# Sixteen gate tiles between the all-row key and value tiles in a hybrid decoder step

## The chip, the cores and the metric

One Trainium2 chip, all 8 cores, one launch. Each core takes every eighth row of the prompt (64 rows) and one of the eight sample rows, and has no exchange with the others. The metric is the device time in microseconds of the slowest core.

## The reference

One layer of a decoder, for a prompt of 512 tokens and 8 sample rows with a past of 2048 tokens, all in fp32, model width 1024:

```python
xn = rmsnorm(h, norm_g)
parts = split(xn @ w_in, (512,)*6 + (768,)*3 + (1024,)*3)
gates = [sigmoid(parts[9 + i] + b_gate[i]) for i in range(3)]
y_a = (gate_b * conv3(gate_c * h_in)) @ w_branch_conv
y_b = stick_breaking(q, k, v) @ w_branch_sb       # 8 heads, all earlier keys
y_c = dilated_attention(qd, kd, vd) @ w_branch_dil  # 3 groups of 4 heads, windows 128, 512, 2048
h = h + (gates[0] * y_a + gates[1] * y_b + gates[2] * y_c) @ w_out
h = h + square(relu(rmsnorm(h, g) @ w_up)) @ w_down
y = rmsnorm(h, g_final)
```

The new keys, values, window caches and convolution states are outputs too. The sample row's past keys and values are gathered from a paged pool.

## The kernel before

**Tiles.** All weights, 78 MB, stream once through each core. They are cut into 148 tiles of 1024 x 128 numbers (0.5 MB), listed in `TILES` in the order in which TensorE takes them; SyncE loads them in pairs (`load_pair`) into a ring of 6 pairs, and a pair's place is free when both its tiles are done (`tile_done`). A tile has a kind, a chunk and the k blocks that it holds. Kinds `sk`, `sv` and chunk 0 of `dk`, `dv` are needed for all 512 rows on every core (the all-row tiles, four each, 16 in all); every other kind is needed only for the core's own rows (66 with the sample row and a pad), which are the stationary side, and its weights the moving one. `sq` and `dq` are own queries, `dk` 1 and `dv` 1 the own keys and values of the third dilated group (width `REST` = 256), `cc`, `ch`, `cb` the convolution's inputs (transposed, 8 tiles of 3 x 66 and 4 of 66 columns), `g0`, `g1`, `g2` the three gates in two chunks of 512 columns, four tiles each: 24 gate tiles. Then come the branches `c`, `a`, `b`, then `out`, `up`, `down`.

**Precision.** A tile's weights are split in two parts: ScalarE rounds them (`make_high`, tile `whi`), VectorE subtracts (`make_low`, tile `rlow`, in place in the ring), and TensorE does three matmuls for each block (`three`, L1363). K blocks 6 and 7 of own tiles are not split (`WHOLE`); they are read straight from the ring against `xw` in one fp32 matmul. `make_high` runs three to four tiles ahead, `make_low` three tiles (`AHEAD_LOW`). For an all-row tile `make_low` is preceded by `sample_product`, the sample row's product done by VectorE.

**Order.** Each engine walks over the same tile numbers u. In its step u it handles the tile's work (rounding ahead, remainder ahead, taking a finished chunk from its bank) and then the stages that `STAGES` lists for u: a number is the tile after which TensorE does the stage, .5 means in the middle of an all-row tile. The stages are the attention's steps, in a hand-written order: `sz` the logits of one pair of heads (stick-breaking), on which ScalarE runs a softplus of four instructions (`softplus_rest`) and VectorE a scan (`stick_sums`); `dz` the sample row's logits by page group, `do` its values; `tdq`, `tdk`, `dvs` turns; `lx`, `lt`, `lo`, `sl`, `slt`, `slo` the dilated softmax; `split_*` the branches' inputs. Engines run in order, so that a stage that waits holds the rounding or the remainders behind it. The tile names in the rows: `psp`, `pw` belong to the softplus and its scan, `lg` to the dilated softmax, `slog` to that of the sample row, `mtmp`, `mix`, `mixs` to the sum of the gated branches.

**Gates before the change.** Tiles 42 to 65, behind the convolution's (30 to 41). VectorE scales each finished chunk, adds the bias row `brow` and writes it to `gate_in` (in `take`); ScalarE takes the tanh one step later into `tg` (`gate`). Gate 0's first tanh brings the load of a table set, and the last tanh is followed by the load of the former one. `brow` shares memory with the rows' slots, so that SyncE loads it only after tile 29, the last all-row tile; bias, xtok and vwin come there too. kwin, sbias and selhd are loaded by ScalarE's queue early on.

**GpSimd** gathers the sample's pages in eight groups (`chunk`; each after the group two before it has been used, `kv_used`) and copies the window caches from DRAM to DRAM (`copy_pieces`, with the tile number that each copy waits for).

## Time and profile before

| | us |
|---|---|
| median of 3 runs | 352.38 (351.07 to 352.85) |
| the profiled execution | 354.55 |
| its span on core 6, the slowest | 352.7 (cores: 347.0 to 352.7) |
| TensorE busy | 339.3 (96%) |
| VectorE busy | 238.8 (68%) |
| ScalarE busy | 186.5 (53%) |
| GpSimd busy | 48.0 (14%) |
| DMA | 98.10 MB, mean 278 GB/s |

The rows are those of core 6, unless another is named. Times in rows start at the first instruction of the span. PE is TensorE's matmul side, PEld its weight loads, DVE VectorE, ACT ScalarE, POOL GpSimd, SPq SyncE's queue. The ends of matmuls are modelled and overlap the next start, so that the pace is read from start to start, and idle times of PE come out somewhat short.

### The profile page before, as it was taken

To read this page: it belongs to the slowest core of one execution; us is meant where nothing else is said; L and a number is where in the kernel's file an instruction comes from. 1 tells how busy PE (TensorE), PEld (TensorE's weight loads), DVE (VectorE), ACT (ScalarE), POOL (GpSimd) and SP (SyncE) were. 2 spreads that over 40 slices of the span, in tenths; PEclk is the share of its full clock that TensorE was granted. 3 is DMA by queue.
4 is the path that set the end of the run, shared out by engine and by line. 5 is a ranking of instruction groups with operands and counts; after the bars stand their busy time and mean duration, and the time that the engine had idled before them with its cause. 6 is when DMAs were issued, how large, how long until landed. Compare 5 with 4: busy or idle time off the path is not lost.

```text
span 352.7 us, 4922 instructions; the slowest of 8 cores (347.0 to 352.7 us)
## 1 busy us (share of the span) xinstructions
PE 339.3 (96%) x1869; PEld 238.7 (68%) x1869; DVE 238.8 (68%) x325; ACT 186.5 (53%) x287; POOL 48.0 (14%) x62
## 2 busy tenths in 40 slices
PE   7799999999999999999998999989999999999993
PEld 7677767777989888899744664544455554446983
DVE  0589694358859662576979567897777775766562
ACT  2679443455474452455159555743576655554631
POOL 3007401457310273100000000000000000000000
PEclk9699999999999999999999999999999999999999
DMA  7999796776996579889999879999999999999901
GB/s 191 334 330 333 248 262 242 207 248 180 264 330 214 164 242 303 235 229 258 329 337 321 248 259 332 328 335 317 352 350 347 337 338 347 338 332 334 370 28 32
DMA packets 18077, 98.10 MB, mean 278 GB/s; under 512 B 2923, under 2 KB 3255, under 8 KB 8693
## 3 DMA queue, kind: packets, MB, share of 16 engines
q1 hardware_dynamic: 13685, 83.38, 72.0%
q0 software_dynamic: 3776, 13.89, 13.1%
q10 hardware_dynamic: 592, 0.51, 0.6%
q8 instruction: 15, 0.25, 0.3%
q14 instruction: 9, 0.07, 0.1%
HBM read 96.82 MB, written 6.44 MB: 293 GB/s over the span
## 4 chain that ended last, share of the span: by engine, by line
PE 78%; DVE 8%; DMA 7%; issue 3%; ACT 3%; DVEq 0%; ACTq 0%
PE bankM L1363 45%; PE bankB L1363 25%; DMA ring<-in_w_dram 7%; DVE rlow L993 4%; PE bankR L1363 3%; PE bankZ L1363 3%; ACT whi L670 1%; PE bankB L1366 1%; PE bankR L1366 1%; DVE mtmp L996 1%; DVE mix L993 1%; DVE h L993 1%; ACT L891 0%; ACT lg L837 0%; DVE lg L996 0%
## 5 line engine op out<-in xcount | busy, mean ns | idle before, releaser
L993 DVE TENSOR_TENSOR rlow<-ring,whi 128x1024 fp32r<-128x1024 f32 (+1 forms) x120 | 139.2, 1180 | 44.4 <-ACT whi L670 43.4
L670 ACT ACTIVATE whi<-ring 128x1024 fp32r<-128x1024 f32 (+1 forms) x120 | 117.7, 1017 | 39.1 <-DMA ring<-in_w_dram 30.5
L1363 PE MATMUL bankM<-whi,xm 128*66 128x512 f32 (+1 forms) x132 | 41.9, 380 | 0.3 <-DVE rlow L993 0.3
L1363 PE MATMUL bankM<-whi,hgs 128*66 128x512 f32 x96 | 35.4, 422 | 0.1
L1363 PE MATMUL bankM<-whi,hids 128*66 128x256 f32 (+1 forms) x144 | 35.1, 332 | 0.0
L1363 PE MATMUL bankB<-xsh,whi 128*128 128x512 f32 (+1 forms) x64 | 25.9, 405 | 3.0 <-DVE xsl L996 3.0
L1363 PEld LDWEIGHTS bankM<-whi,xm 128*66 128x66 f32 x132 | 17.8, 136 | 12.7 <-issue 2.6
L1363 PE MATMUL bankB<-whi,xsh 128*128 128x256 f32 (+1 forms) x72 | 26.3, 365 | 0.0
L610 POOL DMA_INDIRECT kv<-in_kpool_dram,offs x16 | 19.2, 1199 | 46.5 <-DVE offs L1079 22.5
L1363 PE MATMUL bankB<-xsl,whi 128*128 128x512 f32 (+1 forms) x64 | 24.9, 389 | 0.0
L1363 PE MATMUL bankB<-whi,xsl 128*128 128x256 f32 (+1 forms) x72 | 24.8, 344 | 0.0
L1363 PE MATMUL bankB<-rlow,xsh 128*128 128x256 f32 (+1 forms) x72 | 24.7, 344 | 0.0
L1363 PE MATMUL bankB<-xsh,rlow 128*128 128x512 f32 (+1 forms) x64 | 24.7, 386 | 0.0
L1363 PE MATMUL bankM<-rlow,xm 128*66 128x512 f32 (+1 forms) x66 | 23.8, 361 | 0.0
L1363 PE MATMUL bankM<-rlow,hids 128*66 128x256 f32 (+1 forms) x72 | 22.9, 318 | 0.0
L1363 PEld LDWEIGHTS bankM<-whi,hids 128*66 128x66 f32 x144 | 18.8, 137 | 5.5 <-issue 0.9
L1363 PE MATMUL bankM<-xm,whi 128*128 128x396 f32 (+1 forms) x72 | 21.1, 356 | 0.0
L610 POOL DMA_INDIRECT kv<-in_vpool_dram,offs x16 | 18.4, 1148 | 17.6 <-PE bankZ L1363 13.6
L1363 PEld LDWEIGHTS bankM<-whi,hgs 128*66 128x66 f32 x96 | 13.2, 137 | 10.7 <-issue 2.6
L1363 PE MATMUL bankM<-rlow,hgs 128*66 128x512 f32 x48 | 18.8, 393 | 0.0
L1363 PE MATMUL bankM<-ring,xw 128*66 128x512 f32 (+1 forms) x44 | 18.3, 537 | 0.0
L1363 PE MATMUL bankM<-xm,rlow 128*128 128x198 f32 (+1 forms) x72 | 17.6, 250 | 0.0
(268 smaller groups left out, 556.5 us busy)
## 6 DMA issues: line engine op xcount, KB each, us to landing
ring<-in_w_dram SPq DMA_DIRECT2D x73, 1024.0 KB, 8.0
xr<-in_x_dram SPq DMA_DIRECT2D x8, 257.0 KB, 10.2
out_win_k_dram<-in_win_k_dram POOLq DMA_DIRECT2D x3, 534.0 KB, 6.6
out_win_v_dram<-in_win_v_dram POOLq DMA_DIRECT2D x3, 534.0 KB, 8.1
ring<-in_w_dram SPq DMA_DIRECT2D x2, 512.0 KB, 7.4
brow<-in_bgate_dram SPq DMA_DIRECT2D x3, 264.0 KB
bias<-in_bias_dram SPq DMA_DIRECT2D x1, 704.0 KB, 16.9
out_win_k_dram<-in_win_k_dram POOLq DMA_DIRECT2D x1, 445.0 KB, 8.1
```

The costliest lines, as they stand in the source:

```text
L610: nc.gpsimd.indirect_dma_start(out=kv[:, n % 2, j, :], out_offset=None, in_=x["kpool" if n < 4 else "vpool"], in_offset=bass.IndirectOffse ...
L670: return nc.scalar.activation(out, in_, ACT.Copy, **kw)
L993: return nc.vector.tensor_tensor(out, a, b, op)
L996: return nc.vector.scalar_tensor_tensor(out, a, scalar, b, op0, op1)
L1363: return nc.tensor.matmul(out, lhsT, rhs, start=start, stop=stop, **kw)
L1366: return nc.tensor.transpose(out, in_, ident[0:rows, 0:rows])
```

## The change

The tile order: two own tiles follow after each all-row tile of `sv`, `dk` and `dv`, where one did before (the last tile of `dv` has none). They are the four tiles of `dq` 0 and the four of `g0` 0 in the `sv` stage, `g0` 1 and `g1` 0 in the `dk` stage, `g1` 1 and the two of `dq` 1 in the `dv` stage. `dk` 1 and `dv` 1 follow behind the last all-row tile, which is now tile 41 (29 before). The convolution's tiles are 46 to 57, `g2` keeps 58 to 65, and from tile 66 on all is as before. `STAGES` is rewritten: the stick-breaking steps keep to all-row tiles, one every three tiles, and the dilated softmax runs from 49 to 62 (41 to 58 before).

The gates: their sums are made in place over the bias rows, in `gates` (two gates, memory of its own) and `last_gate`. The bias rows of `g0` and `g1` are loaded at pair 8, that of `g2` behind the last all-row tile. The tanh of the first four chunks is taken at stages 60 to 63 (`gate`), in place; that of `g2` as before. `gate_in`, `tg` and `brow` go. kwin, sbias and selhd move from ScalarE's queue to SyncE's, behind the last all-row tile. GpSimd's copies get new tile numbers.

```diff
     cut(_kind, 0, KC)
 
 REST = NG * GH * HD - COLS
-for _kind, _own in (("sv", [("dq", 0, COLS, k) for k in range(0, KC, 2)]),
-                    ("dk", [("dq", 1, REST, 0), ("dq", 1, REST, 4), ("dk", 1, REST, 0), ("dk", 1, REST, 4)]),
-                    ("dv", [("dv", 1, REST, 0), ("dv", 1, REST, 4)])):
+BESIDE = {"sv": (("dq", 0, COLS), ("g0", 0, COLS)), "dk": (("g0", 1, COLS), ("g1", 0, COLS)),
+          "dv": (("g1", 1, COLS), ("dq", 1, REST))}
+for _kind, _chunks in BESIDE.items():
+    _own = [(kind, chunk, width, k) for kind, chunk, width in _chunks for k in range(0, KC, KC * P // width)]
     for _i, _k in enumerate(range(0, KC, 2)):
         cut(_kind, 0, KC, row_blocks=(_k,))
-        if _i < len(_own):
-            _own_kind, _chunk, _width, _own_k = _own[_i]
+        for _own_kind, _chunk, _width, _own_k in _own[2 * _i:2 * _i + 2]:
             cut(_own_kind, _chunk, KC, _width, (_own_k,))
+for _kind in ("dk", "dv"):
+    cut(_kind, 1, KC, REST)
 for _t in range(4):
     cut("cc", _t, KC, P)
     cut("ch", _t, KC, P)
 for _t in range(4):
     cut("cb", _t, KC, P)
-for _b in range(3):
-    for _n in range(2):
-        cut(f"g{_b}", _n, KC)
+for _n in range(2):
+    cut("g2", _n, KC)
...
 WARM_UP = 17
+GATE_BIAS_AT = 8
...
-STAGES = [(6, "ks", 0), (7, "ks_", 0), (7, "ok", 0), (13, "ks", 1), (13, "ks_", 1), (21, "ks", 2), (21, "ks_", 2), (25, "ok", 1),
-          (27, "ks", 3), (27, "ks_", 3)]
+STAGES = [(6, "ks", 0), (7, "ks_", 0), (7, "ok", 0), (18, "ks", 1), (18, "ks_", 1), (30, "ks", 2), (30, "ks_", 2), (32, "ok", 1),
+          (40, "ks", 3), (40, "ks_", 3)]
+STAGES += [(STAT_STEP + 0.5, "stat", 0), (8, "tq", 0), (11.5, "dz", 0), (11, "sz", 0), (14.5, "dz", 1), (14, "sz", 1),
+           (14, "pe", 0), (17.5, "dz", 2), (17, "st", 0), (17, "st_", 0), (17, "pe", 1), (17, "dz", 3), (20.5, "dz_", 0),
+           (20, "st", 1), (20, "st_", 1), (23.5, "so", 0), (23.5, "so_", 0), (23, "sz", 2), (26.5, "doff", 0),
+           (26.5, "doff_", 0), (26, "pe", 2), (29.5, "so", 1), (29.5, "so_", 1), (29, "dt", 0), (29, "dt_", 0),
+           (32.5, "sz", 3), (32, "st", 2), (32, "st_", 2), (32, "pe", 3), (32, "do", 0), (35.5, "so", 2), (35.5, "so_", 2),
+           (35, "st", 3), (35, "st_", 3), (35, "do", 1), (38.5, "so", 3), (38.5, "so_", 3), (38, "do", 2), (41, "do", 3),
+           (41, "do_", 0), (42, "dred", 0), (43, "dred_", 0)]
+STAGES += [(42, "tdq", 0), (43, "tdq_", 0), (43, "tdq", 1), (44, "tdq_", 1), (45, "tdk", 0), (46, "tdk_", 0), (47, "dvs", 0), (48, "dvs_", 0)]
+STAGES += [(49, "lx", 0), (50, "lx_", 0), (51, "lxe", 0), (50, "lx", 1), (51, "lx_", 1), (52, "ln", 0), (52, "lxe", 1), (53, "sl", 0),
+           (53, "ln", 1), (53, "lt", 0), (54, "lt_", 0), (54, "sl_", 0), (55, "sle", 0), (55, "lt", 1), (56, "lt_", 1), (56, "sln", 0),
+           (57, "slt", 0), (57, "lo", 0), (58, "slt_", 0), (58, "lo_", 0), (59, "slo", 0), (60, "slo_", 0), (61, "split_sb", 0),
+           (62, "split_dil", 0)]
+STAGES += [(60 + _n, "gate", _n) for _n in range(4)]
...
         later = place("later", [P, P])
-        selhd = place("selhd", [GH, 2, P])
         maskb = place("maskb", [P, S], BF16)
-        sbias = place("sbias", [GH, NG * (P + 1)])
-        kwin = place("kwin", [P, NG, 2, P])
-        pages = place("pages", [P, PAGES], I32)
-        pagef = place("pagef", [P, PAGES])
+        gates = place("gates", [W, 2, D])
...
-        tg = kv_of()("tg", [W, 3, D])
+        last_gate = kv_of()("last_gate", [W, D])
...
-        brow = [put(f"brow{b}", [W, D]) for b in range(2)]
-        put = slots_of()
-        put("ahead_of_bias2", [P, 10 + 2 * KC, 2, W])
-        brow.append(put("brow2", [W, D]))
+        sbias, selhd = put("sbias", [GH, NG * (P + 1)]), put("selhd", [GH, 2, P])
...
+        def gate_columns(b, cols):
+            return gates[:, b, cols] if b < 2 else last_gate[:, cols]
...
+                if n == GATE_BIAS_AT:
+                    for b in range(2):
+                        sp.dma_start(gates[:, b, :], x["bgate"][b]).then_inc(gate_bias_in[b], 16)
+                if n == KV_END // 2 + RING:
                     sp.wait_ge(tile_done, KV_END)
-                    for b in range(2):
-                        sp.dma_start(brow[b][:], x["bgate"][b]).then_inc(brow_in[b], 16)
                     sp.wait_ge(kv_used, 8)
                     sp.dma_start(xtok[:], x["xtok"]).then_inc(xtok_in, 16)
                     sp.dma_start(bias[:].rearrange("p a b -> p (a b)"), x["bias"]).then_inc(bias_in, 16)
+                    sp.dma_start(kwin[:], x["kwin"]).then_inc(kwin_in, 16)
+                    sp.dma_start(sbias[:], x["sbias"]).then_inc(sbias_in, 16)
                     sp.dma_start(vwin[:], x["vwin"]).then_inc(vwin_in, 16)
+                    sp.dma_start(selhd[:], x["selhd"]).then_inc(selhd_in, 16)
+                    await_bank(sp, "sz3")
+                    sp.wait_ge(own_k_made, 1)
+                    sp.dma_start(last_gate[:], x["bgate"][2]).then_inc(gate_bias_in[2], 16)
                 if n == FIRST["out", 0] // 2 + RING:
                     await_taken(sp, "slo")
                     await_taken(sp, "lo")
-                    sp.wait_ge(gate_made, 6)
                     sp.dma_start(gfin[:], x["gfin"]).then_inc(gfin_in, 16)
...
-                if n == LAST["ch", 3] // 2 + RING + 6:
-                    sp.wait_ge(bins_lo, 1)
-                    sp.wait_ge(conv_out, 32)
-                    sp.dma_start(brow[2][:], x["bgate"][2]).then_inc(brow_in[2], 16)
...
             chunk(1)
             copy_pieces(0, 2, 5)
             chunk(2)
-            copy_pieces(11)
+            copy_pieces(12)
             chunk(3)
             chunk(4)
-            copy_pieces(15)
+            copy_pieces(18)
             chunk(5)
-            copy_pieces(17, 19, 21, 23)
+            copy_pieces(20, 22, 24, 26, 28, 30)
             chunk(6)
+            copy_pieces(34)
             chunk(7)
-            copy_pieces(26, 28, 30, 32, 34)
+            copy_pieces(37, 40)
...
-            for name, dst in (("later", later), ("selhd", selhd), ("sbias", sbias)):
-                act.dma_start(dst[:], x[name]).then_inc(small_in, 16)
-            act.dma_start(kwin[:], x["kwin"]).then_inc(kwin_in, 16)
+            act.dma_start(later[:], x["later"]).then_inc(later_in, 16)
...
                 await_taken(act, (f"g{b}", n))
-                if (b, n) == (0, 0):
-                    act.wait_ge(v_out, 16)
-                nc.scalar.activation(tg[:, b, COLS * n:COLS * n + COLS], gate_in[:, n, :], ACT.Tanh, scale=0.5).then_inc(gate_made, 1)
+                part = gate_columns(b, slice(COLS * n, COLS * n + COLS))
+                nc.scalar.activation(part, part, ACT.Tanh, scale=0.5).then_inc(gate_made, 1)
...
-                elif gated[0:1] == "g":
-                    gate(int(gated[1]), gate_chunk)
+                elif gated == "g2":
+                    gate(2, gate_chunk)
...
                     b = int(kind[1])
-                    dve.wait_ge(brow_in[b], 16)
-                    if b:
-                        dve.wait_ge(gate_made, 2 * b + n - 1)
-                    stt(gate_in[:, n, :], await_chunk(dve, chunk)[0:W, :], rs[0:W, RC + 5:RC + 6], brow[b][:, COLS * n:COLS * n + COLS],
-                        ALU.mult, ALU.add).then_inc(taken(chunk), 1)
+                    dve.wait_ge(gate_bias_in[b], 16)
+                    part = gate_columns(b, slice(COLS * n, COLS * n + COLS))
+                    stt(part, await_chunk(dve, chunk)[0:W, :], rs[0:W, RC + 5:RC + 6], part, ALU.mult, ALU.add).then_inc(taken(chunk), 1)
...
-                    gate = tg[:, "abc".index(kind), cols]
+                    gate = gate_columns("abc".index(kind), cols)
...
             def sample_logits(_):
-                dve.wait_ge(small_in, 48)
+                dve.wait_ge(sbias_in, 16)
...
                 pe.wait_ge(dtot_made, 1)
-                pe.wait_ge(small_in, 48)
+                pe.wait_ge(later_in, 16)
...
                 pe.wait_ge(vwin_in, 16)
+                pe.wait_ge(selhd_in, 16)
```

## Rows read from the trace of the kernel before

**Rows 1.** Spans of the cores, with their mean granted TensorE clock: core 4 and core 6.
```profile
core 4: 349.9 us, clock 0.993
...
core 6: 352.7 us, clock 0.988
```

**Rows 2.** The page, part 4: shares of the chain that ended last, by engine.
```profile
PE 78%; DVE 8%; DMA 7%; issue 3%; ACT 3%; DVEq 0%; ACTq 0%
```

**Rows 3.** Core 6 by stage: stretch, length, PE, PEld, DVE, ACT, POOL busy, PEclk, DMA, GB/s.
```profile
40.00:142.00 102.00, 102.00 (x691) 80.47 (x693) 65.13 (x82) 48.29 (x81) 32.35 (x33) 1.00 0.78 240
...
172.00:222.00 50.00, 48.21 (x230) 27.74 (x229) 37.85 (x55) 29.09 (x44) 0.00 (x0) 1.00 0.92 305
```

**Rows 4.** PE in order of time, core 6, gates: start, us, line, operation, out<-in, count.
```profile
212.85 1.88 PE L1363 MATMUL bankM<-ring,xw 128*66 128x512 f32 x4
214.17 0.80 PE L1363 MATMUL bankM<-whi,xm 128*66 128x512 f32 x1
...
218.69 1.88 PE L1363 MATMUL bankM<-ring,xw 128*66 128x512 f32 x4
```

**Rows 5.** ACT in order of time, core 6, 160 to 224 us.
```profile
177.90 1.06 ACT L670 ACTIVATE whi<-ring 128x1024 fp32r<-128x1024 f32 x1 [8.80 <-DMA ring<-in_w_dram]
178.86 0.86 ACT L837 ACTIVATE lg<-lg,lstat 128x704 f32<-128x704 f32 x1
...
222.13 1.28 ACT L891 ACT_TABLE_LOAD   x1
```

**Rows 6.** PE in order of time, core 6, gates; in brackets idle before, and releaser.
```profile
178.05 1.88 PE L1363 MATMUL bankM<-ring,xw 128*66 128x512 f32 x4
180.27 0.45 PE L1363 MATMUL bankM<-whi,xm 128*66 128x512 f32 x1 [0.34 <-DVE rlow L993]
...
186.14 0.88 PE L1366 MATMUL bankB<-ident,lg 128*128 128x128 f32 x6 [1.03 <-DVE lg L1259]
...
190.98 0.44 PE L1366 MATMUL bankB<-ident,lg 128*128 128x128 f32 x2 [0.42 <-DVE slog L996]
```

**Rows 7.** PE's waits on core 4 from 170 to 222 us: us, times, longest.
```profile
PE bankB L1366 <- DVE lg L1259: 0.4, 1, 0.4
PE bankB L1366 <- DVE slog L996: 0.3, 1, 0.3
```

**Rows 8.** PE in order of time, core 6, behind the gates.
```profile
230.26 0.42 PE L1363 MATMUL bankM<-whi,bins 128*66 128x512 f32 x1 [1.05 <-DVE mtmp L996]
...
241.81 0.42 PE L1363 MATMUL bankM<-whi,mixs 128*66 128x512 f32 x1 [0.69 <-DVE mixs L996]
```

**Rows 9.** Instructions of tile gate_in: ns min/median/max, first and last start in us.
```profile
L996 DVE SCALAR_TENSOR_TENSOR gate_in<-bankM,rs,brow x6: 732/746/747, 186.0 to 220.7; 66x512 f32<-66x512 f32 x6
L889 ACT ACTIVATE tg<-gate_in x6: 613/632/632, 187.6 to 221.5; 66x512 f32<-66x512 f32 x6
```

**Rows 10.** The page, part 6: issue of the bias table, KB, us to landing.
```profile
bias<-in_bias_dram SPq DMA_DIRECT2D x1, 704.0 KB, 16.9
```

**Rows 11.** The chain that ended last, in order of time: start, us, what.
```profile
68.75 1.01 PE bankZ L1363 x32
...
83.35 1.01 PE bankZ L1363 x32
...
97.35 1.08 PE bankR L1363 x3
...
99.99 2.10 PE bankB L1363 x12
...
104.42 1.42 PE bankM L1363 x12
...
146.60 2.48 PE bankM L1363 x16
```

**Rows 12.** DVE in order of time, core 6, third softplus chain.
```profile
101.17 0.69 DVE L996 SCALAR_TENSOR_TENSOR psp<-pz,psp 128x512 f32<-128x512 f32 x1 [4.74 <-ACT psp L765]
...
103.77 1.53 DVE L996 SCALAR_TENSOR_TENSOR sample_sum_of<-ring,x_sample,sample_sum_of 128x512 f32<-128x512 f32 x2
105.33 1.22 DVE L993 TENSOR_TENSOR rlow<-ring,whi 128x1024 fp32r<-128x1024 f32 x1
```

More of the change, by code:

```diff
@@ L309, in decoder_step @@
         put = pages_of()
-        put("ahead_of_vwin", [P, 3 * D])
-        vwin = put("vwin", [P, NG, 2 * P])
+        put("ahead_of_kwin", [P, D + 2 * LW])
+        kwin, vwin = put("kwin", [P, NG, 2, P]), put("vwin", [P, NG, 2 * P])
         slots_of = region(2 * KC * S)
@@ L349, in decoder_step @@
         slog = put("slog", [GH, NG * (P + 1)])
-        gate_in = put("gate_in", [W, 2, COLS])
         put = stick_of()
@@ L374, in decoder_step @@
         xvar, xscr = put("xvar", [P, NRS - RC]), put("xscr", [P, NRS - RC])
+        pages, pagef = put("pages", [P, PAGES], I32), put("pagef", [P, PAGES])
         put = lg_of()
@@ L412, in decoder_step @@
         x_in = [sem(f"x_in{i}") for i in range(KC)]
-        cvec_in, mask_in, pages_in, small_in, bias_in = (sem(n) for n in ("cvec_in", "mask_in", "pages_in", "small_in", "bias_in"))
+        cvec_in, mask_in, pages_in, later_in, bias_in = (sem(n) for n in ("cvec_in", "mask_in", "pages_in", "later_in", "bias_in"))
         sample_summed, own_k_made, v_out = (sem(n) for n in ("sample_summed", "own_k_made", "v_out"))
@@ L424, in decoder_step @@
         rs_made, gate_made, xtok_in, gfin_in = (sem(n) for n in ("rs_made", "gate_made", "xtok_in", "gfin_in"))
-        brow_in = [sem(f"brow_in{b}") for b in range(3)]
+        gate_bias_in = [sem(f"gate_bias_in{b}") for b in range(3)]
+        sbias_in, selhd_in = sem("sbias_in"), sem("selhd_in")
         xroot_made = sem("xroot_made")
@@ L560, in _ @@
                     sp.dma_start(mask[:], x["mask"]).then_inc(mask_in, 16)
-                if n == KV_END // 2 + RING + 1:
+                if n == GATE_BIAS_AT:
+                    for b in range(2):
+                        sp.dma_start(gates[:, b, :], x["bgate"][b]).then_inc(gate_bias_in[b], 16)
+                if n == KV_END // 2 + RING:
                     sp.wait_ge(tile_done, KV_END)
-                    for b in range(2):
-                        sp.dma_start(brow[b][:], x["bgate"][b]).then_inc(brow_in[b], 16)
                     sp.wait_ge(kv_used, 8)
@@ L942, in _ @@
                           lt_=dilated_turned, lo_=dilated_out, slt_=sample_dilated_turned, split_sb=split_sb, split_dil=split_dil,
-                          split_conv=split_conv, tm_=mix_high, th_=h_high, tu_=hidden_high,
+                          split_conv=split_conv, gate=lambda i: gate(i // 2, i % 2), tm_=mix_high, th_=h_high, tu_=hidden_high,
                           hsq=lambda n: sum_squares(("out", n), hstat, hsq_made),
```

7 lines of the change are left out of this document (removed), and 5 rows, old and new, of the table STAGES.

## The prediction

> **What bounds the kernel now.** I read the cores first, then the shares of the chain that ended last, the engine times by stage, and only then single waits. The profiled execution took 354.55 us; its slowest core, core 6, spans 352.7 us [rows 1], so 1.85 us lie around the span. The median shown is 352.38 us, 2.2 us less; its slowest core spans about 350.5 us if the same lies around it. Core 4 spans 349.9 us [rows 1]. TensorE carries 78% of the chain, DMA 7% [rows 2]. By stages [rows 3]: from 40 to 142 us, where the all-row tiles are, TensorE has no idle time and the DMA engines are busy for 0.78 at 240 GB/s; from 172 to 222 us, where all 24 gate tiles are, DMA is at 0.92 and 305 GB/s and TensorE is idle for 1.8 us. So the traffic is uneven, and one expects a gate stage that is bound by DMA. But a gate chunk of four tiles, 2.1 MB, keeps TensorE for 5.84 us (212.85 to 218.69) [rows 4]: at 360 GB/s both would be done together. The ring ran dry at one place only: ScalarE waits 8.80 us for weights until 177.90 [rows 5]. TensorE then still has finished tiles ahead of it, and its own waits in the gate stage are 0.34, 1.03 and 0.42 us [rows 6].
>
> **The tiles that move.** Sixteen gate tiles go from the gate stage to the places between all-row tiles. Each is the same matmuls as before: 4 chunks x 5.84 = 23.4 us [rows 4] leave one stage and enter the other. Nothing is hidden by this, since TensorE is busy in both. The dk1 and dv1 tiles (four, 5.7 us) go behind the last all-row tile, dq1 stays ahead of it; their matmuls are the same too. What the change can win is only time in which TensorE stands still.
>
> **What it wins.** The ring refills while TensorE works on all-row tiles and convolution tiles (2.48 us each [rows 11], against 1.46 for a gate tile), and the loads of bias and windows meet that slow stage. So the dry place goes. On core 6 the whole-row tile that began at 178.05 kept TensorE until 180.27, 2.22 us, where the same group from 212.85 to 214.17 takes 1.32 [rows 4, 6]: 0.90 us. The turn of the softmax waits 1.03 us for VectorE's `lg`, whose exponential stood in ScalarE's queue behind the weights that came late [rows 5, 6]. The next turn waits 0.42 us for `slog`. In the new order this chain has convolution tiles between its first steps, so both go: 0.90 + 1.03 + 0.42 = 2.35 us. On core 4 the two turns wait 0.4 and 0.3 us and there is no third place [rows 7]: 0.7 us. The waits behind the gates stay: 1.05 us at 230.26 for `mtmp`, 0.69 us at 241.81 for `mixs` [rows 8]. The order of every engine is unchanged there; they hang on the last gate's tanh (0.63 us, at 221.5) and the table load behind it (1.28 us) [rows 5, 9], which stay where they are.
>
> **The steps at no cost.** Four tanh calls and the first table load move to steps 60 to 63. ScalarE has three roundings of 1.06 us besides: 2.5 + 1.3 + 3.2 = 7.0 us in 5.84 us of TensorE [rows 4, 5, 9]. It falls back by 1.2 us; weights are rounded three tiles (4.4 us) ahead and VectorE needs 1.2 us of that, so the lead covers it; without it 1.2 us would be due. The four sums of these gates (0.75 us each [rows 9]) and 12 remainders of 1.22 us [rows 12] enter the stage where VectorE is busy for 65.1 of 102 us [rows 3]; the four tiles that leave take 4 us with them: about 79 us in 119.7 us, enough on average. SyncE now issues kwin, sbias, selhd and a gate bias too, behind its wait for the last all-row tile, and the next weights stand behind them. Its added waits (`sz3`, the own keys) were over some ten tiles earlier. The ring is full at that point and lasts 12 tiles, some 27 us, so 5 us of issuing cost nothing. Bias is wanted some 15 us after its issue (two narrow tiles, four of convolution); if it again takes 16.9 us to land [rows 10], VectorE waits 2 us with three finished convolution tiles (7.4 us) ahead of TensorE: 0. On ScalarE's queue three issues fewer come at about 31 us, ahead of work that TensorE doesn't wait for: 0. The first two gate biases (0.5 MB behind pair 8) are ten tiles ahead of their use. GpSimd's window copies are spread over the longer stage; its gathers keep their place between the logits (rival C).
>
> **What it costs.** VectorE works in order, three tiles ahead of TensorE, and after stick-breaking logits it is held until ScalarE's softplus is done. The third set (`sz2`, the tile that gets number 23) stands in the trace at 97.35 us: VectorE is idle 4.74 us, scans from 101.17 and is free at 103.77, 6.42 us after the all-row tile's end [rows 11, 12]. Before the change it then owed the next all-row tile's sample product (1.53 us) and remainder (1.22 us), ready at 106.55, while TensorE reached that tile at about 106.6 (105.84 and 0.8 us of other work) [rows 11, 12]: just in time. Now it owes two gate remainders first (2 x 1.2), the sum of a gate (0.7), then those 2.75: 6.42 + 2.4 + 0.7 + 2.75 = 12.3 us. TensorE reaches this tile, number 29, after logits 1.08, two gate tiles 2.9, an all-row tile with the offset 4.43 (99.99 to 104.42) and two gate tiles 2.9 = 11.3 us [rows 4, 11]. So it waits 1.0 us. At the other four softplus chains a value tile of 5.6 us lies between, or the logits run in the middle of a tile, and I find 2 us and more of slack. The wait isn't in the trace: its bounds are 0 (VectorE's instructions overlap by some 0.1 us, and the old margin held) and five such waits, 5.0 us; I take 1.0, by the one row that is as tight.
>
> **The sum.** Core 6: 352.7 - 2.35 + 1.0 = 351.35 us of span, 353.2 with the 1.85 us around it, against 354.55: a gain of 1.35. Core 4: 349.9 - 0.7 + 1.0 = 350.2, a loss of 0.3. Core 6 stays the slowest. The median's slowest core lies between the two (350.5 us), so I take the middle of both: 0.55 us, 352.38 - 0.55 = 351.8 us. A measurement of this kernel can tell about 0.5%, 1.8 us, from no change. This case's own range: 350.5 to 353.2.
>
> **A rule that speaks for more.** The Trainium skill, Trace Analysis, section Optimization Strategy, says that where the most-contended engine changes over time, interleaving the regimes may make a kernel faster. By it this change would give what rival A gives. The trace agrees on the uneven traffic [rows 3]; the waits [rows 6, 7] show how little of it reaches TensorE.
>
> **Rivals.** (A) The stages even out and no new wait comes: 2.35 us won, and up to 1.74 us more if the waits behind the gates were due to late weights too [rows 8]. For it: DMA at 0.92 from 172 us on [rows 3]. Against: the wait at 230.26 is for VectorE. 352.38 - 2.35 = 350.0 us, down to 348.3. (B) Slower: VectorE's lead breaks after each of the five softplus chains, at the second all-row tile behind it. Price 5 x 1.0 us, less 0.7 to 2.35 won: 355.0 to 356.7 us. It decides once such a chain takes some 2 us more than in the row, for instance because ScalarE, with three roundings per all-row tile for two, comes later to the logits. For it: VectorE is idle 4.74 us in the one chain shown, and that idle time can't be used [rows 12]. Against: 79 of 119.7 us is a light load. (C) The gather of the fourth page group comes late. It is released by the second group's logits, which end at 69.76 (68.75 + 1.01), and is needed at 83.35 [rows 11]: 13.6 us, and about 13.9 in the new order (one gate tile more, one small step less). With more weights asked for meanwhile it may land 3 us late; of that 0.3 is covered: +2.7 - 0.55 = 354.5 us. (D) The ring still runs dry, since the late loads (1.5 MB) now meet the convolution tiles: nothing won, 1.0 lost, 353.4 us; against it stand 5.0 us of TensorE per pair there.
>
> **Chances.** Forecast 0.53, A 0.22, B 0.13, C 0.05, D 0.07. Faster by over 0.5% (under 350.6): nearly all of A and a little of the forecast, 0.24. Slower by over 0.5% (above 354.1): B and C, 0.18. Within it: 0.58. For 8 in 10 the range takes in the upper half of A, D, and part of C: 349.8 to 354.5 us.
>
> **What would show each step.** Gone: ScalarE's wait of 8.80 us for weights and TensorE's for `lg` and `slog`. New: a wait of TensorE of about 1 us for `rlow` ahead of the fourth key tile (number 29), and none ahead of the other all-row tiles. Unchanged: 5.84 us per gate chunk, summed over its places, and the waits of about 1.05 and 0.7 us at `mtmp` and `mixs`. The DMA share rises before 165 us. The prediction is wrong if TensorE waits for `rlow` at more than two places in the key and value stage, or if its waits behind the gates shrink.

## The result, and the profile after

The changed kernel takes 369.56 us (median of 6, 361.77 to 403.54), the kernel before beside it 352.28 us (median of 6). Three of the six (375.5 to 403.5 us) are disturbed executions such as the kernel before has too, and every ratio here leaves them out. The other three are 361.8, 362.2 and 363.6 us: 1.0284 of the kernel before, 95% interval 1.0260 to 1.0308. The change makes the kernel slower by 10 us. The forecast was 351.8 us, the range 349.8 to 354.5; the time lies far outside it.

The profiled execution took 363.63 us. The cores come first again, as in [rows 1]. Against its own span before, core 0 is where it was, cores 3 and 5 are 1.0 to 1.5 us longer and core 7 2.5 us; cores 1, 2, 4 and 6 are 11.9, 9.4, 7.6 and 4.1 us longer, and these four have a lower clock:

```profile
core 0: 346.7 us, clock 0.994
core 1: 361.8 us, clock 0.971
core 2: 358.9 us, clock 0.980
core 3: 349.1 us, clock 0.989
core 4: 357.5 us, clock 0.980
core 5: 348.4 us, clock 0.994
core 6: 356.8 us, clock 0.983
core 7: 349.6 us, clock 0.998
```

All eight run the same program, so the cause must be one that hits cores unequally; a transfer is the first candidate. The waits of TensorE name it. Core 1 (what is waited for, total, times, longest, us):

```profile
PE bankZ L1361 <- DMA kv<-in_vpool_dram,offs: 6.1, 2, 5.1
PE bankB L1361 <- DVE xsl L996: 2.8, 1, 2.8
PE bankM L1361 <- DVE mtmp L996: 1.1, 1, 1.1
PE bankZ L1361 <- POOL ones L616: 1.0, 1, 1.0
PE bankB L1361 <- DVE rlow L993: 0.8, 1, 0.8
PE bankM L1361 <- DVE mixs L996: 0.7, 1, 0.7
PE bankB L1364 <- DVE sself L1270: 0.6, 1, 0.6
```

The first line is the gather of value pages that GpSimd issues by `chunk(6)` and `chunk(7)`. Core 0 has the same list without it, and with 1.9 us for `xsl`. The gather stands in the chain of core 1, in order of time (start, us, what):

```profile
139.57 1.04 PE bankZ L1361 x8
...
143.50 0.95 POOL kv L612
...
144.72 19.55 DMA kv<-in_vpool_dram,offs
164.31 1.93 PE bankZ L1361 x8
166.24 2.76 PE bankM L1361 x12
...
210.47 0.34 PE bankB L1364 x3
210.81 5.03 PE bankB L1361 x24
```

The last page took 19.55 us to land. The last four pages, those of `chunk(7)`, before the change (core 6), then after it (core 1):

```profile
DMA to landing us min/median/max: 4.9/7.7/8.7
```

```profile
DMA to landing us min/median/max: 14.5/15.0/19.5
```

Before the change none was waited for. The window copies, which stand in the same queue of GpSimd, land later just as much. Issues by size, first before the change, then after, on the same two cores (KB each, us to landing):

```profile
out_win_k_dram<-in_win_k_dram POOLq DMA_DIRECT2D x3, 534.0 KB, 6.6
out_win_v_dram<-in_win_v_dram POOLq DMA_DIRECT2D x3, 534.0 KB, 8.1
...
out_win_k_dram<-in_win_k_dram POOLq DMA_DIRECT2D x1, 219.0 KB, 7.1
```

```profile
out_win_k_dram<-in_win_k_dram POOLq DMA_DIRECT2D x3, 534.0 KB, 17.5
out_win_v_dram<-in_win_v_dram POOLq DMA_DIRECT2D x3, 534.0 KB, 20.2
...
bias<-in_bias_dram SPq DMA_DIRECT2D x1, 704.0 KB, 7.4
...
out_win_k_dram<-in_win_k_dram POOLq DMA_DIRECT2D x1, 219.0 KB, 20.7
```

A copy of 219 KB takes as long as one of 534 KB: most of this time is spent behind the copies ahead of it in the queue. On core 1 those issued at 102.8, 106.9, 112.8 and 120.3 us land about 5 us apart, at 122.4, 127.7, 133.0 and 137.8. On core 0, which waits for no gather, those issued between 95 and 125 us take 9.9 to 13.2 us.

The wait isn't all. In the chain above, the eight matmuls behind the gather take 1.93 us where eight like them took 1.04 at 139.57. Core 1 by stages (columns as in [rows 3]):

```profile
40.00:142.00 102.00, 101.18 (x613) 72.19 (x612) 68.48 (x80) 52.05 (x80) 28.79 (x31) 1.00 0.89 254
150.00:158.00 8.00, 8.00 (x62) 6.90 (x63) 2.11 (x3) 1.73 (x3) 0.57 (x1) 1.00 0.98 271
158.00:164.00 6.00, 1.21 (x8) 1.01 (x6) 0.00 (x0) 0.84 (x1) 0.00 (x0) 0.96 1.01 259
164.00:174.00 10.00, 9.69 (x45) 7.28 (x46) 3.75 (x7) 2.13 (x6) 0.00 (x0) 0.51 0.48 145
...
211.00:215.00 4.00, 4.00 (x20) 3.55 (x20) 1.64 (x5) 0.03 (x1) 0.00 (x0) 0.57 0.80 264
172.00:222.00 50.00, 49.43 (x338) 44.33 (x337) 35.44 (x72) 26.10 (x54) 0.00 (x0) 0.95 0.68 227
```

TensorE is busy for 1.21 of 6 us, and then the granted clock is 0.51: it has fallen from 2.4 to 1.2 GHz, for 10.2 us from 163.5 us on. It falls a second time at 211.3, for 3.4 us, behind the convolution tiles, where the last wait of the list above stands (`sself`, 0.6 us). So core 1 can be accounted for against core 0: 2.9 us that lay between them before too (349.9 and 347.0; now as then core 1 waits longer for `xsl` and has 3.4 us at 1.2 GHz near 10 us, and core 0 has not), 6.1 us of waits for gathers, and half of 13.6 us at the lower clock, 6.8: 15.8 us, measured 15.1. The traffic has evened out as the change means it to (0.89 for 0.78 in the key and value stage, 0.68 for 0.92 in the window from 172 to 222 us [rows 3]; on core 0, which isn't late, 0.92 and 0.81).

### The profile page after: what moved, and what is told of

Read it like the earlier page. It is cut to its first block, busy times and chain, and to the rows that moved or that the text cites. A ratio compares the mean times of both kernels' runs of the same rounds, so it can differ in the third digit from the quotient of the medians.

```text
span 361.8 us, 4923 instructions; the slowest of 8 cores (346.7 to 361.8 us)
## 1 busy us (share of the span) xinstructions
PE 342.6 (95%) x1869; PEld 242.2 (67%) x1869; DVE 239.4 (66%) x325; ACT 186.4 (52%) x287; POOL 47.7 (13%) x62
## 4 chain that ended last, share of the span: by engine, by line
PE 76%; DVE 11%; DMA 7%; issue 2%; ACT 2%; POOL 1%; DVEq 0%; ACTq 0%
PE bankM L1361 47%; PE bankB L1361 22%; DMA kv<-in_vpool_dram,offs 5%; DVE rlow L993 5%; PE bankR L1361 3%; PE bankZ L1361 3%; DMA ring<-in_w_dram 2%; PE bankB L1364 1%; POOL kv L612 1%; PE bankR L1364 1%; DVE mtmp L996 1%; ACT whi L673 1%; DVE mix L993 1%; DVE convu L993 1%; DVE convt L993 0%
## 5 line engine op out<-in xcount | busy, mean ns | idle before, releaser
L993 DVE TENSOR_TENSOR rlow<-ring,whi 128x1024 fp32r<-128x1024 f32 (+2 forms) x120 | 139.3, 1181 | 54.0 <-ACT whi L673 53.1
L673 ACT ACTIVATE whi<-ring 128x1024 fp32r<-128x1024 f32 (+2 forms) x120 | 116.9, 1017 | 22.1 <-DMA ring<-in_w_dram 14.5
L1361 PEld LDWEIGHTS bankM<-whi,xm 128*66 128x66 f32 x132 | 18.8, 145 | 13.7 <-issue 4.5
L1361 PE MATMUL bankB<-whi,xsh 128*128 128x256 f32 (+1 forms) x72 | 27.1, 377 | 0.0
L1361 PE MATMUL bankM<-rlow,xm 128*66 128x512 f32 (+1 forms) x66 | 24.7, 374 | 0.0
L1361 PE MATMUL bankB<-xsl,whi 128*128 128x512 f32 (+1 forms) x64 | 24.1, 376 | 0.0
L1361 PE MATMUL bankM<-rlow,hids 128*66 128x256 f32 (+1 forms) x72 | 22.9, 318 | 0.0
## 6 DMA issues: line engine op xcount, KB each, us to landing
out_win_k_dram<-in_win_k_dram POOLq DMA_DIRECT2D x3, 534.0 KB, 17.5
out_win_v_dram<-in_win_v_dram POOLq DMA_DIRECT2D x3, 534.0 KB, 20.2
```

What stands on the lines that cost most here:

```text
L673: return nc.scalar.activation(out, in_, ACT.Copy, **kw)
L993: return nc.vector.tensor_tensor(out, a, b, op)
L1361: return nc.tensor.matmul(out, lhsT, rhs, start=start, stop=stop, **kw)
```

## The experiments

Two things had to be told apart: what makes the gather late, and what makes the clock fall. Besides, does the rest of the change do what the sum said?

**Gathers first.** GpSimd's queue in the order of before; nothing else.

```diff
-            copy_pieces(20, 22, 24, 26, 28, 30)
+            copy_pieces(20, 22, 24, 26)
             chunk(6)
-            copy_pieces(34)
             chunk(7)
-            copy_pieces(37, 40)
+            copy_pieces(37, 38, 40, 42, 44)
```

> Changed kernel, but with the order of GpSimd's queue as before the change: four window copies ahead of the third value gather, none between it and the last, five behind it. Nothing else differs. Theory 1 (the last gather stands behind window copies in GpSimd's DMA queue): the gather lands some 8 us after its issue instead of 18 (before the change 7.5), TensorE's waits for it (6.1 us on core 1, 6.0 on core 2, 5.1 on core 6) go, and with them the stretch at 1.2 GHz that followed it (10.24 us on core 1, which cost about half of that). Core 1 then comes down by 6 + 5 us to about 351 us of span, the kernel to 353 to 355 us. Theory 2 (the traffic of the weights by itself delays the gather): it still lands 15 us or more after its issue, the waits stay, 361 to 363 us. The stretches at 1.2 GHz from 198 to 211 us, if they have a cause of their own, stay in both.

1.0134 (1.0100 to 1.0169), some 357 us. On core 1 the eight pages landed in 5.5 us (median) where they took 14.3, and no core waits for them. That much of theory 1 holds, and the weights alone are no cause. But the time is 2 to 4 us above what was expected: five copies now meet the bias table. It takes 17.4 to 18.3 us to land (7.4 to 12.4 in the changed kernel, by core), VectorE waits 2.5 us for it on core 5, and TensorE 1.7 to 2.1 us for `sself` on every core, with 3.4 to 10.2 us at 1.2 GHz from 200 us on behind it. Core 0 (columns as above):

```profile
195.00:200.00 5.00, 4.46 (x41) 4.32 (x40) 4.76 (x11) 2.62 (x5) 0.00 (x0) 1.00 1.01 332
200.00:207.00 7.00, 5.81 (x25) 5.28 (x25) 3.27 (x9) 0.18 (x1) 0.00 (x0) 0.51 0.77 286
```

**One copy moved.** Only the copy between the last two gathers goes behind them.

```diff
             copy_pieces(20, 22, 24, 26, 28, 30)
             chunk(6)
-            copy_pieces(34)
             chunk(7)
-            copy_pieces(37, 40)
+            copy_pieces(36, 37, 40)
```

> Changed kernel, with the one copy between the last two gathers moved behind the last; six copies still stand ahead of the third value gather. Theory 1a (only what stands directly ahead delays it): as the experiment with all gathers first, 353 to 355 us. Theory 1b (a backlog of all six copies is still being moved when the last gather is issued at 141 us): the gather still lands 12 us or more after its issue, some 2 to 4 us of the wait of 6 us stay, 357 to 361 us. Theory 2 (weights): no change, 361 to 363 us.

1.0095 (1.0052 to 1.0138), some 356 us; on core 1 the pages landed in 9.5 us, and the longest wait for them is 0.7 us. Cores differ in how far their copies lag, so like is to be compared with like: core 0 of this run has copies as late as core 1 of the changed kernel (17.5 to 20.1 us), and its last page landed in 13.4 us, for 19.5 there and 8.8 on core 0 of the run with the gathers first. So the one copy directly ahead makes some 6 us of the delay and two of the six copies ahead of them some 5; but the latter are nearly covered by the margin (wait of 0.4 us), and nearly the whole wait comes from the one copy. Above the kernel before, this run shows a fall of the clock on cores 4 to 7, which begins between 197 and 202 us and lasts 3.4 to 6.8 us; core 4, the slowest, also waits 1.7 us for `sself`, the others 0.6.

**The order alone, in the kernel before.**

```diff
-            copy_pieces(17, 19, 21, 23)
+            copy_pieces(17, 18, 19, 20, 21, 23)
             chunk(6)
+            copy_pieces(25)
             chunk(7)
-            copy_pieces(26, 28, 30, 32, 34)
+            copy_pieces(28, 30)
```

> Kernel before the change, with the changed order of GpSimd's queue alone: six copies ahead of the third value gather, one between it and the last. Theory 1: the gather, which landed 7.5 us after its issue with some 2 us to spare, lands 15 to 18 us after it; TensorE waits 5 to 9 us at the last value logits, and the kernel takes 357 to 363 us. Theory 2: the order does nothing, within 1 us of 352.4 us.

1.0175 (1.0150 to 1.0200), 358.7 us. The pages landed in 11.8 us on core 1, TensorE waits 1.9 to 4.8 us for them, and the clock then falls on all eight cores, with no gate tile moved. Its core 1:

```profile
PE bankZ L1364 <- DMA kv<-in_vpool_dram,offs: 4.5, 1, 4.5
```

```profile
134.00:143.00 9.00, 5.91 (x41) 4.74 (x40) 0.77 (x1) 1.69 (x2) 0.58 (x1) 1.00 0.95 265
143.00:152.00 9.00, 7.57 (x37) 5.91 (x37) 3.61 (x7) 0.49 (x2) 0.00 (x0) 0.62 0.65 202
```

The queue's order by itself costs the kernel before 6 us, of the 10 of the change.

**Without copies.** Both kernels with the one line of `copy_pieces` that issues the copy taken out, and the wait for them at the end. The windows are then not written.

```diff
-                    pool.dma_start(dst, src).then_inc(win_out, 16)
...
-            sp.wait_ge(win_out, 16 * len(COPIES))
```

> Changed kernel without the 14 window copies (9 MB moved from one place in memory to another are left out, so that output is not written). It measures what the rest of the change does. Theory 1: the gather lands in 6 to 8 us, no wait for it; 349 to 353 us. Theory 2 (weights): the gather still lands 12 us or more after its issue and TensorE waits for it. If the stretches at 1.2 GHz near 200 to 210 us come from the narrow tiles with small steps among them and not from traffic, they are still there.

> Kernel before the change without its 14 window copies (that output is not written). With the changed kernel without copies (1.0007 of the kernel before) it gives what the moved tiles and late tables do by themselves. If the copies cost the kernel before nothing: within 0.5 us of 352.4, and the rest of the change is worth about -0.5 to +0.5 us, as the prediction's sum had it (-0.55). If the copies cost the kernel before 1 us or more as well: 350 to 351.5 us, and the rest of the change loses 1 us or more, which the sum did not have.

The changed kernel: 1.0007 (0.9982 to 1.0032), 353.1 us; gathers land in 6.5 us on core 1, and no core waits for one. The kernel before: 0.9983 (0.9966 to 0.9999), 351.9 us. Without the queue's trouble the change costs some 0.8 us rather than 10, and even these are not sure, as the intervals overlap; 3.4 us at 1.2 GHz are still there on cores 0 and 7, from 198 us on, at the wait of 0.6 us for `sself`.

**Is it the stop that lowers the clock?** Changed kernel without copies, its last gather held back.

```diff
             chunk(6)
+            pool.wait_ge(tile_done, 40)
             chunk(7)
```

> Changed kernel without window copies (that output is not written), its last gather held back by a wait for tile 39's end (151.7 us without copies), so that it lands at about 164 us and is needed at 158.2: a wait of 5 to 6 us with no copy traffic at all. Theory S (the stop of TensorE is what brings the clock down): 3.4 to 10.2 us at 1.2 GHz from about 163 us on all cores, costing half of that, and the kernel takes 5.5 + 2 to 5 us more than without copies (353.1), 360 to 364 us. Theory M (the heavy traffic brings it down, or is needed with the stop): the clock stays at 2.4 GHz there, 358 to 359 us.

It takes 359.5 and 359.7 us; there is no ratio. The gather landed earlier than planned, so the stops were 2.4 to 4.4 us. Cores 1, 2, 4, 5, 6 and 7 (2.6 to 4.4 us) then show 3.4 to 10.2 us at 1.2 GHz, cores 0 and 3 (2.5 and 2.4 us) none. Core 1 (stop of 3.60 us), then core 0:

```profile
158.00:162.00 4.00, 1.78 (x8) 0.20 (x8) 0.00 (x0) 0.00 (x0) 0.00 (x0) 0.65 0.84 272
162.00:170.00 8.00, 8.00 (x43) 7.25 (x40) 3.96 (x7) 2.22 (x7) 0.00 (x0) 0.54 0.02 10
```

```profile
158.00:162.00 4.00, 3.79 (x35) 2.95 (x36) 2.66 (x5) 0.18 (x1) 0.00 (x0) 1.00 0.62 221
162.00:170.00 8.00, 8.00 (x59) 7.38 (x58) 5.10 (x8) 6.21 (x15) 0.00 (x0) 1.00 0.68 220
```

Theory S holds: a stop does it without any copy traffic. The length of the stop alone doesn't decide: here 2.5 us left the clock up, and in the kernel before with the new order 1.9, 2.3 and 2.5 us brought it down on cores 6, 4 and 2. What else decides stays open.

**The second fall.** First the whole softmax was moved, then only its last turn.

```diff
-STAGES += [(49, "lx", 0), (50, "lx_", 0), ...
+STAGES += [(53, "lx", 0), (54, "lx_", 0), ...
```

> Changed kernel with the 24 steps of the dilated softmax four tiles later, so that its turns and sums stand among the 512-column gate tiles as before the change, not among the narrow convolution tiles; GpSimd's queue stays as changed. Theory N (the second stretch at 1.2 GHz, 198 to 211 us, comes from the place of these steps: a wait of 0.6 us or more behind tiles with 66 and 132 columns): it and the wait for the sample's weights of 0.6 us go; the waits for the last gather and the stretch at 1.2 GHz behind them stay; cores with such a stretch gain 2 to 4 us, the kernel comes to 358 to 361 us. Theory T (the second stretch is an after-effect of the first wait or of traffic): it stays, 361 to 363 us.

1.0427 (1.0383 to 1.0471), 368 us, worse than either theory. The wait for `sself` is gone on seven cores, but TensorE now waits 2.2 us for `lg` and 2.3 us for a remainder on all, and 3.4 us at 1.2 GHz are still found on each core between 199 and 210 us or near 230. Four tiles are too far; where VectorE is held up in that order was not followed. So this run tells nothing about theory N.

```diff
-           (57, "slt", 0), (57, "lo", 0), (58, "slt_", 0), (58, "lo_", 0), (59, "slo", 0), (60, "slo_", 0), (61, "split_sb", 0),
-           (62, "split_dil", 0)]
+           (58, "slt", 0), (58, "lo", 0), (59, "slt_", 0), (59, "lo_", 0), (60, "slo", 0), (61, "slo_", 0), (62, "split_sb", 0),
+           (63, "split_dil", 0)]
```

> Changed kernel, its queue as it is, with the turn of the sample's dilated weights, both sums and the splits that follow one tile later (58 for 57). VectorE's result is then ready 1.2 us before TensorE asks. Theory W (TensorE's wait of 0.6 us behind the narrow tiles brings the clock down): that wait goes, and the stretch at 1.2 GHz between 198 and 215 us (3.41 us on cores 1, 2, 3 and 4) goes on all cores; each of them gains some 2 us, the wait for the gather stays, 359 to 361 us. Theory C (the narrow tiles with their 66 and 132 columns bring it down, wait or not): the stretches stay, 361 to 363 us.

1.0262 (1.0219 to 1.0305), 362 us; the gather waits are as they were. The wait for `sself` is gone, and so is the second stretch at 1.2 GHz, on all eight cores. In the changed kernel core 3 had it, with no stop for a gather at all; here core 1 at about the same place:

```profile
195.00:201.60 6.60, 6.02 (x37) 5.39 (x37) 4.66 (x12) 0.40 (x2) 0.00 (x0) 0.74 0.79 279
```

```profile
195.00:201.00 6.00, 6.00 (x60) 5.97 (x57) 5.69 (x13) 4.38 (x11) 0.00 (x0) 1.00 0.45 165
```

Theory W holds, and the five later runs with the turn at this place show no such stretch either, on eight cores each. The wait doesn't bring the clock down each time: with it four of eight cores kept theirs in the changed kernel, six without copies, and what decides between them is open. The sums over `v` that stand behind the wait show the price: ten matmuls take 2.29 us on core 3 and 1.35 on core 5, whose clock stayed up after the same wait.

**Where is room for the copies?** Four placings of the 14 were tried. The first, alone and then with the softmax four tiles later, puts the last five from tile 46 on, behind the bias.

```diff
-            copy_pieces(20, 22, 24, 26, 28, 30)
+            copy_pieces(20, 22, 24, 26)
             chunk(6)
-            copy_pieces(34)
             chunk(7)
-            copy_pieces(37, 40)
+            copy_pieces(46, 48, 50, 52, 54)
```

> Changed kernel; four window copies ahead of the third value gather, none between it and the last, and the other five from tile 46 on (46, 48, 50, 52, 54), when the bias and window loads are in, not from tile 37 on. In the experiment with all gathers first, the bias took 18.2 us to land and TensorE waited 1.7 to 2.1 us for the sample's weights, and all cores but two had 6.8 to 10.2 us at 1.2 GHz. If the copies beside the bias made that: the bias lands in 8 to 12 us, the wait is back at 0.6 us, at most 3.4 us at 1.2 GHz on a few cores, and the kernel takes 352 to 354 us, as without copies. If not: 356 to 358 us as there.

> Both: copies as in the last one, softmax steps four tiles later. No wait for a gather, none for the sample's weights, no stretch at 1.2 GHz between 140 and 340 us. What is left is the changed kernel as the prediction had it, less the 0.6 us: 350.5 to 352 us, 0.995 to 0.999 of the kernel before. If moving the steps makes a new wait (the tiles that multiply by the gates need their sums by tile 67), it is 1 to 3 us more.

1.0472 (1.0427 to 1.0517) and 1.0618 (1.0565 to 1.0671): 369 and 375 us, the worst of all, where 352 to 354 and 350.5 to 352 were expected. In the second the wait of 2.3 us for a remainder, known from the late softmax, comes on top. The bias does land in 11.5 us on core 1 of the first. But these five meet the weights that are to fill the ring up for the gate stage, and ScalarE waits for the ring on core 1 of the first:

```profile
195.42 0.84 ACT L672 ACTIVATE whi<-ring 128x768 fp32r<-128x768 f32 x1 [9.64 <-DMA ring<-in_w_dram]
```

TensorE stops for 5.3 us at `convu`, which stands behind that instruction on ScalarE, and stays at 1.2 GHz for 27 us. All eight cores have such a stretch, of 6.8 us or more. No gather is late here; the copies take time of the DMA engines from the weights. The Trainium skill, DMA: Bandwidth & Descriptors, section Issuing engines are not separate DMA queues, has it that all issuing engines share the same 16 DMA engines and interleave on them; this trace agrees: from 185 to 190 us their share is 1.03 at 231 GB/s, in the run without copies 0.93 at 351.

The next puts two more copies early.

```diff
-            copy_pieces(12)
+            copy_pieces(9, 12)
             chunk(3)
             chunk(4)
-            copy_pieces(18)
+            copy_pieces(15, 18)
             chunk(5)
-            copy_pieces(20, 22, 24, 26, 28, 30)
+            copy_pieces(20, 22, 24, 26, 28)
             chunk(6)
-            copy_pieces(34)
             chunk(7)
-            copy_pieces(37, 40)
+            copy_pieces(36, 38)
```

> Changed kernel with the 14 window copies placed to keep clear of both places found so far: two more of them early (from tiles 9 and 15 on), five instead of six ahead of the third value gather, none between it and the last, only two behind it (36, 38). If the copies' places alone made the loss: the last gather lands in 6 to 9 us, no wait of TensorE over 0.5 us for it, the bias in 8 to 12 us, TensorE's wait for the sample's weights stays at 0.6 us, at most 3.4 us at 1.2 GHz on some cores, and the kernel takes 352.5 to 354.5 us. If the queue has no free place for them in the new order, a new wait for a key gather or for weights comes instead, and it is 355 us or more.

> Both: copies as in the first of these, turn and sums one tile later. If both readings hold, no gather wait, no wait for the sample's weights, no stretch at 1.2 GHz behind the first 20 us: 351 to 353 us, 0.996 to 1.001 of the kernel before. With a new wait from the copies 354 us or more.

The first takes 355.3 and 358.0 us, where 352.5 to 354.5 were expected, and has no ratio; the second, with the last turn one tile later as well, 1.0041 (1.0009 to 1.0074). Both have a new wait: two copies stand directly ahead of the fourth key gather, and TensorE waits up to 1.8 us for it. This is rival C of the prediction, at last at its own place. Between 20 and 340 us no core of the second shows a fall of the clock in the profiled execution (354.2 us), and its stops there are under 2 us. Another execution took 355.9 us with its slowest core at a clock of 0.981 (0.988 in the profiled one), so that this may not hold for all.

**None ahead of the keys.** With the last turn one tile later too:

```diff
-            copy_pieces(0, 2, 5)
+            copy_pieces(0, 2, 5, 8)
             chunk(2)
-            copy_pieces(12)
             chunk(3)
+            copy_pieces(15)
             chunk(4)
-            copy_pieces(18)
+            copy_pieces(18, 19)
             chunk(5)
-            copy_pieces(20, 22, 24, 26, 28, 30)
+            copy_pieces(21, 23, 25, 27)
             chunk(6)
-            copy_pieces(34)
             chunk(7)
-            copy_pieces(37, 40)
+            copy_pieces(36, 38, 40)
```

> Changed kernel, sample's turn one tile later, copies from tiles 0, 2, 5, 8, 15, 18, 19, 21, 23, 25, 27 and, behind the last gather, 36, 38, 40: none stands directly ahead of a key gather, and none starts within 20 us of the third value gather. In the run with copies earlier and the turn later, TensorE waited up to 1.8 us for the fourth key gather, behind two copies. If the queue has room: no wait of TensorE for a gather over 0.5 us, 351 to 352.5 us, 0.996 to 1.000 of the kernel before. If it has none: a wait for a gather or for weights of 1 us or more somewhere, or the bias late by the three copies beside it, 353 us or more.

> The same with one copy of the last three moved to tile 20, ahead of the fourth value gather's issue or just behind it, so that only two (36, 38) meet the bias load. If the last is a matter of the copies beside the bias: this one is faster than it by 0.5 us or more; if not, the same within 0.5 us.

> Changed kernel without window copies (that output is not written), sample's turn one tile later: neither gather wait nor the wait of 0.6 us. Against the changed kernel without copies (1.0007 of the kernel before) the 3.41 us at 1.2 GHz on cores 0 and 7 go; against the kernel before without copies (0.9983) it shows what the moved tiles win. By the prediction's sum (2.35 us won on core 6, 0.7 on the others, 1.0 lost) it is 0.996 to 0.999 of the kernel before, 350.8 to 352 us; by rival A 350 us.

The first is faster than the kernel before: 0.9973 (0.9959 to 0.9986), 351.35 us against 352.94. No core waits for a gather, and between 20 and 340 us none drops to 1.2 GHz; its slowest core, 3:

```profile
20.00:340.00 320.00, 317.28 (x1778) 220.93 (x1776) 229.43 (x307) 172.62 (x266) 45.84 (x46) 1.00 0.91 289
```

The copies are as late as ever (20.4 to 22.9 us on core 4 for those issued between 95 and 125 us), but the last eight pages land in 9.2 us at most there: late copies cost nothing where nothing stands behind them. Moving one copy from tile 40 to tile 20 in it gives 1.0020 (0.9989 to 1.0051): core 6 waits 3.7 us for value gathers again, and its clock falls. The bias wasn't the matter (11.3 and 10.7 us on the slowest cores); the one copy more ahead of the gathers is the only other difference. The changed kernel without copies, last turn later, takes 0.9969 (0.9952 to 0.9986).

**The tiles or the copies' places?** The kernel before with its copies in like places, and the mended kernel again beside it.

```diff
-            copy_pieces(0, 2, 5)
+            copy_pieces(0, 2, 5, 7)
             chunk(2)
-            copy_pieces(11)
             chunk(3)
+            copy_pieces(12)
             chunk(4)
-            copy_pieces(15)
+            copy_pieces(13, 14)
             chunk(5)
-            copy_pieces(17, 19, 21, 23)
+            copy_pieces(15, 17, 18, 19)
             chunk(6)
             chunk(7)
-            copy_pieces(26, 28, 30, 32, 34)
+            copy_pieces(26, 27, 28)
```

> Kernel before the change, its window copies in the places that served the mended one best (four ahead of the third key gather, none between it and the fourth, one and two around the first value gathers, four, then none until the last gather is issued, three behind it). Without any copies the kernel before took 0.9983 of its time. If the gain of the mended kernel is the copies' alone: 0.997 to 0.998 of the kernel before, as the mended one. If it is the moved tiles': 0.999 to 1.001.

> The mended kernel once more (changed kernel, copies with none ahead of the keys' last gather, sample's turn one tile later), on the same chip as the one with the copies moved in the kernel before: 0.9973 of the kernel before, between 0.996 and 0.999.

The kernel before in the new places: 0.9990 (0.9970 to 1.0009), no different from itself. The mended kernel: 0.9967 (0.9948 to 0.9987). It is the second time that its interval leaves 1 out. The two intervals overlap, so that the tiles' own part, some 0.2%, is likely but not shown.

## Why the prediction was wrong

**The step that failed** is one sentence among the steps at no cost: "GpSimd's window copies are spread over the longer stage; its gathers keep their place between the logits (rival C)." The gathers keep their place between the logits, but not between the copies. Of the copies, six for four stand ahead of the third value gather, and one for none ahead of the last. With the weights of the gate tiles in the same stage (DMA share 0.89 for 0.78, core 1) the copies fall behind and queue up, 17 to 20 us to landing for 7 to 8, and the gather stands behind them: 19.5 us for the last page, where the longest of the four took 8.7 before the change. The prediction counted queues for SyncE and ScalarE, and did not count how many copies lie ahead of each gather in GpSimd's. The Trainium skill, DMA: Bandwidth & Descriptors, section Two DMAs through the same engine are not ordered, says that within one queue of a DMA engine descriptors start in order; the pages behind the copies (14.3 us) and ahead of them (5.5 us) agree with it.

**Rival C** had the mechanism, a gather that comes late, but at the fourth key gather, with 2.7 us and a chance of 0.05. That place had no wait. The margin of the last value gather was not read. Before the change its last page, issued at 132.8 us, landed at 140.3 (core 6), and TensorE took it 1.5 us later:

```profile
141.81 1.06 PE L1363 MATMUL bankZ<-kv,dT 128*32 128x512 f32 x8
```

**The clock was no term of the sum.** Every stop was priced at its length. Behind a gather's stop the runs show up to 10.2 us at 1.2 GHz on top, and 3.4 us behind a wait of 0.6 us at the end of the convolution tiles, on cores 1 to 4. With it a gather that is 6 us late costs 11 on core 1. That made the range too narrow: all its cases were sums of waits.

**"So both go"** (the waits for `lg` and `slog`) held to the letter; what is late next in their place is `sself`, 0.6 us, and this wait stands behind 66- and 132-column matmuls and no longer among gates. The prediction named no successor for it.

**What held.** TensorE waits for `rlow` once per core, ahead of tile 29, 0.82 us (forecast 1.0):

```profile
114.66 0.50 PE L1361 MATMUL bankB<-xsh,whi 128*128 128x512 f32 x1 [0.82 <-DVE rlow L993]
```

ScalarE's wait of 8.80 us for weights is gone, as are those for `lg` and `slog`; `mtmp` and `mixs` stay at 1.1 and 0.7 us; a gate chunk takes 5.84 us still, here between the same tiles as in [rows 4]:

```profile
206.70 1.88 PE L1361 MATMUL bankM<-ring,xw 128*66 128x512 f32 x4
...
212.54 1.88 PE L1361 MATMUL bankM<-ring,xw 128*66 128x512 f32 x4
```

Rivals B and D fell: no second wait for `rlow`, no dry ring (ScalarE's longest wait for weights is 2.2 us). The two signs that were to show the prediction wrong, `rlow` at more than two places and shorter waits behind the gates, did not come either: no sign was named for a late gather. The sum for what it covered, -0.55 us, agrees with the two kernels without copies once the last turn is a tile later (0.9969 against 0.9983, -0.5 us), though their intervals overlap; as the turn stood in the change it was +0.8. Where rival A had 2.35 us, the mended kernel shows some 0.3%, 1 us. The Trainium skill, Perfetto Trace Analysis, section Optimization Strategy, says that interleaving regimes with different most-contended engines may improve performance. The mended kernel (0.9973 and 0.9967) agrees, by little, and the changed kernel as it stood (1.0284) does not.

## What to carry to other kernels

When DMA work is spread into a stage, write out for every queue which transfers stand ahead of each one that is waited for, GpSimd's too, and read each one's margin in the trace; a large background copy needs a place where neither a gather behind it, nor a table, nor the weights' ring is short just then. A long time to landing is no harm by itself; it tells of a backlog, and what counts is what stands behind it. A stop of TensorE costs more than its length when the clock falls behind it, so the place of a small wait matters: move the step by one tile rather than leave 0.6 us. And a schedule change that evens traffic out is to be judged with background copies taken out too, since their placing can cost ten times what the change wins (10 us against some 1 us here).

## What the hardware showed that was not expected

- The clock fell behind a wait of 0.6 us, on four of eight cores of the changed kernel, when the stretch ahead of it was convolution tiles of 66 and 132 columns; behind a wait of 0.82 us among 512-column matmuls (114.66 us on core 1) it fell on none.
- Behind stops for a gather without any copies, 2.4 and 2.5 us left the clock up on two cores, 2.6 to 4.4 us lowered it on the other six, for 3.4 to 10.2 us; in another run 1.9 us lowered it for 3.4 us. So a like delay costs one core nothing on top and another up to 5 us.
- One copy of 534 KB directly ahead of a gather in GpSimd's queue made 1.9% of this kernel's time (1.0284 against 1.0095).
- 534 KB copies from memory to memory took 6.6 to 8.1 us to landing in one order and 17.5 to 20.2 us in another, and a 219 KB copy 7.1 and 20.7 us: a backlog in one queue, not the length of a copy. The loads of weights issued between 70 and 165 us bore their part: 12.8 us to landing (median, core 1), 7.9 before the change (core 6) and 6.0 in the changed kernel without copies (core 1), though TensorE waited for none of them.
